# Two attentions joined with the stages behind them, a gate block moved beside attention, and ranking dealt over other slots

## The diff under test

1. The ranking's plan names `crowded` slots, in which no piece of the ranking is set as long as its deadline allows; before the first slot more pieces of chunk 1 may be done.
2. The second block of `m_z` (512 columns of `w_in`) is no longer a part of the input products: it is made beside the dilated attention, read as it is, and its Silu comes after that attention.
3. `pair_attention` takes `then`, the work behind it, and runs it in the same stage, with waits on single semaphores for the barrier. The dilated attention is joined so with the latent projections, the latent attention with the merge products, the transposes and the first output product. Four pairs of transposes now come two before that product and two inside it.

```diff
@@ -1734,6 +1734,12 @@
             score_at[c] = max(ready + 1, read_at[c - 1] + 1) if c and ready >= 0 or c > 2 else -1
             read_at[c] = even(max(score_at[c] + 2, when[c - 1]["ranked"] + 1)) if c > 1 else -2
             rank_at[c] = max(read_at[c] + 1, -1)
+        crowded = set()
+        for t in range(NT):
+            for lo, hi in ((5, 11), (47, 57)):
+                crowded.update(range(base_of(t) + lo, base_of(t) + hi))
+        crowded.update(range(3 * TILE + 5, 3 * TILE + 11))
+        crowded.update(range(8, 15))
         plan_chunk(0)
         plan_chunk(1)
         for n in range(-1, slots):
@@ -1741,6 +1747,8 @@
             if n >= 0 and c < C:
                 left, slack = pieces(c)["routed"] - at_piece, start_of[c] - ROWS - 4 - n
                 room = 1 if left <= slack else 2 if left <= 2 * slack else 3
+                if n in crowded and left + 1 <= slack:
+                    room = 0
             count = 0
             while count < room and c < C:
                 marks = pieces(c)
@@ -1748,7 +1756,7 @@
                     break
                 if at_piece == marks["exped"] and c and n < exp_at[c] + 2:
                     break
-                if n < 0 and c == 1 and at_piece == 12:
+                if n < 0 and c == 1 and at_piece == marks["routed"]:
                     break
                 at_piece += 1
                 count += 1
@@ -2786,7 +2794,7 @@
                 mod.add_weights()
             rqk.append((weights.add([(w, 0, P, KD)], i * 512, 512, 1), qT if i < 3 else kT, i % 3 * 4))
         rc = weights.add([(w, 0, P, KD)], 5120, 416, 1)
-        rmz = weights.add([(w, 0, P, KD)], 5536, 512, 2)
+        rmz = weights.add([(w, 0, P, KD)], 5536, 512, 1)
@@ -2910,15 +2918,12 @@
         def bias_of(p, t):
             both = [by_group(bias[:, 2 * p + i, :]) for i in range(2)]
             return both if t else [b[:, :, P:T] for b in both]
+        rmz_last = weights.add([(w, 0, P, KD)], 6048, 512, 1)
         rm0 = weights.add([(w, 0, P, KD)], 6560, 512, 1)
         def read_gates(act, first):
             return lambda g, t, b: act.copy(mg[:, t, (g + first) * 512:(g + first + 1) * 512], b)
-        pair_attention(4, lambda p, i, g: head(qT, p, i, g), lambda p, i, g: head(kT, p, i, g),
-                       lambda p, i, g, c: vt[:, c, g * DA_W + (2 * p + i) * DA_D:g * DA_W + (2 * p + i + 1) * DA_D],
-                       DA_G, float(DA_D) ** -0.5, bias_of, az, yaT,
-                       beside=[(rm0, lambda act, g, t, b: act.copy(mg[:, t, 0:512], b))])
+        place_of_attention = place[0]
         place[0] = at_phase
         vm = sb([P, NT, LA_W], name="la_v")
         merge_at = place[0]
...
         kr, qr = key_ropes_in.claim(1), roped.claim(1)
         last_uq, last_ukv = ruq.first + ruq.count - 1, rukv.first + rukv.count - 1
+        ends = {}
+        def beside_read(eng):
+            for run in (rmz_last, rm0):
+                n = run.first
+                for half in range(2):
+                    eng.wait_ge(bank_read[n % RING][half].sem, n // RING + 1)
...
         def tensor(pe):
-            product(pe, [(ruq, "tokens", lambda k: latT[:, k, :], None), (rukv, "tokens", lambda k: latT[:, 2, :], None)])
+            pe.wait_ge(biased.sem, ends["biased"])
+            pe.wait_ge(copied.sem, ends["copied"])
+            beside_read(pe)
+            for n in range(ruq.first, ruq.first + ruq.count):
+                pe.wait_ge(landed[n % RING].sem, (n // RING + 1) * 32)
+                for t in range(NT):
+                    pe.wait_ge(bank_read[n % RING][t].sem, n // RING)
+                    if 2 * (n % RING) + t == 1:
+                        pe.wait_ge(gated.sem, ends["gated"])
+                    for o, l, r, first, end in half_products(bank(n % RING, t), ruq, n % RING, t, "tokens",
+                                                             lambda k: latT[:, k, :], None):
+                        last = pe.matmul(o, l, r, start=first, stop=end)
+                    last.then_inc(half_done[t].sem, 1)
+            pe.wait_ge(gated.sem, ends["gated"])
+            product(pe, [(rukv, "tokens", lambda k: latT[:, 2, :], None)])
             pe.wait_ge(key_ropes_in.sem, kr + 1)
             for half in range(2):
@@ -2975,6 +3008,10 @@
         def scalar(act):
             load_latent(act)
+            beside_read(act)
+            act.activation(mz[:, 4:KD, :], mz[:, 4:KD, :], ACT.Silu)
+            act.wait_ge(gated.sem, ends["gated"])
             read_out(act, 0, ruq, read_q(act.copy, 0))
             read_out(act, 0, rukv, split(act.copy, 0))
             read_out(act, 1, rukv, split(act.copy, 1))
@@ -2997,45 +3034,110 @@
             ins.then_inc(roped.sem, 1)
             for j in range(len(turns)):
                 copy_turn(dve, dve.tensor_copy, j)
-        stage(tensor=tensor, scalar=scalar, vector=vector)
+        def projections(biased_all, copied_all, gated_all):
+            ends.update(biased=biased_all, copied=copied_all, gated=gated_all)
+            return dict(tensor=tensor, scalar=scalar, vector=vector)
+        place_of_projections, place[0] = place[0], place_of_attention
+        pair_attention(4, lambda p, i, g: head(qT, p, i, g), lambda p, i, g: head(kT, p, i, g),
+                       lambda p, i, g, c: vt[:, c, g * DA_W + (2 * p + i) * DA_D:g * DA_W + (2 * p + i + 1) * DA_D],
+                       DA_G, float(DA_D) ** -0.5, bias_of, az, yaT,
+                       beside=[(rmz_last, lambda act, g, half, b: act.copy(mz[:, 4 + 2 * half:6 + 2 * half, :], two(b)),
+                                "features", four),
+                               (rm0, lambda act, g, t, b: act.copy(mg[:, t, 0:512], b), "tokens", None)],
+                       then=projections)
+        place[0] = place_of_projections
         place[0] = tokens_at
         ymT = sb([P, KD, T], name="ymT")
         rm = weights.add([(w, 0, P, KD)], 6560 + 512, 512, 3)
         mask = causal[:, :].unsqueeze(1)
-        pair_attention(KD, lambda p, i, g: qkT[:, 0, 2 * p + i, :], lambda p, i, g: qkT[:, 1, 2 * p + i, :],
-                       lambda p, i, g, c: vm[:, c, (2 * p + i) * LA_V:(2 * p + i + 1) * LA_V],
-                       1, float(LA_QK) ** -0.5, lambda p, t: [mask[:, :, (1 - t) * P:T]] * 2, mz, ymT,
...
+        mT = nc.alloc_sbuf_tensor_at(f"mergedT_{layer}", [P, KD, T], F32, offset=merge_at)
         ra = weights.add([(a["w_out_a_2"][layer], 0, P, 4)], 0, 512, 2)
         rb = weights.add([(a["w_out_b_2"][layer], 0, P, KD)], 0, 512, 2)
         ro = weights.add([(a["w_o_2"][layer], 0, P, KD)], 0, 512, 2)
-        gated = to_dve.claim(1)
-        def tensor(pe):
-            product(pe, [(ra, "tokens", lambda k: yaT[:, k, :], None), (rb, "tokens", lambda k: ymT[:, k, :], None)])
-        def scalar(act):
-            act.activation(mg[:, :, :], mg[:, :, :], ACT.Sigmoid).then_inc(to_dve.sem, 1)
-        def vector(dve):
-            dve.wait_ge(to_dve.sem, gated + 1)
-            read_both(dve, ra, lambda g, t, b: dve.tensor_tensor(
-                mg[:, t, at(g, 512)], mg[:, t, at(g, 512)], b, ALU.mult))
-            def add_gated(g, t, b):
-                gated_b = mg[:, t, D + g * 512:D + (g + 1) * 512]
-                chains["vector"](dve.tensor_tensor(gated_b, gated_b, b, ALU.mult))
-                return dve.tensor_tensor(mg[:, t, at(g, 512)], mg[:, t, at(g, 512)], gated_b, ALU.add)
-            read_both(dve, rb, add_gated)
-        stage(tensor=tensor, vector=vector, scalar=scalar)
-        transpose_stage([(lambda t, c=c: mg[:, t, c * P:(c + 1) * P], mT[:, c, :]) for c in range(KD)])
+        turn_banks = (6, 7, 2 * (rb.first % RING), 2 * (rb.first % RING) + 1)
+        def merge(biased_all, copied_all, gated_all):
+            gated_gates = to_dve.claim(1)
+            m0, mo0 = moved.claim(4), moved_out.claim(4)
+            def gates_read(eng):
+                for n in range(rm.first, rm.first + rm.count):
+                    for half in range(2):
+                        eng.wait_ge(bank_read[n % RING][half].sem, n // RING + 1)
+            def merge_products(pe, run, operand):
+                for n in range(run.first, run.first + run.count):
+                    pe.wait_ge(landed[n % RING].sem, (n // RING + 1) * 32)
+                    for t in range(NT):
+                        pe.wait_ge(bank_read[n % RING][t].sem, n // RING)
+                        if 2 * (n % RING) + t == 1:
+                            pe.wait_ge(gated.sem, gated_all)
+                        for o, l, r, first, end in half_products(bank(n % RING, t), run, n % RING, t, "tokens", operand, None):
+                            last = pe.matmul(o, l, r, start=first, stop=end)
+                        last.then_inc(half_done[t].sem, 1)
+            def turn_merged(pe, pair):
+                for n in (rb.first + pair // 2,):
+                    for t in range(NT):
+                        pe.wait_ge(bank_read[n % RING][t].sem, n // RING + 1)
```

(81 more changed lines are left out.)

## What the kernel has to compute

```python
def peer_ffn(x, w_q, subkeys, u_tab, v_tab):       # blocks of 128 tokens
    q = (xb @ w_q).reshape(n, PEER_HEADS, 2, PEER_HALF)
    s = jnp.einsum('nhpc,pkc->nhpk', q, sk)
    sv, si = lax.top_k(s, PEER_TOPK)
    cand = sv[:, :, 0, :, None] + sv[:, :, 1, None, :]
    fv, fi = lax.top_k(cand.reshape(n, PEER_HEADS, PEER_TOPK * PEER_TOPK), PEER_TOPK)
...
    u = u_tab[eid]
    act = jax.nn.gelu(jnp.einsum('nhkd,nd->nhk', u, xb))
    return jnp.einsum('nhk,nhkd->nd', gw * act, v_tab[eid])

def hybrid_layer(...):
    h = rms_norm(x, norm_g) * (1 + scale[:, None]) + shift[:, None]
    a_qkv, a_z, m_cq, m_ckv, m_kr, m_z, merge = jnp.split(h @ w_in, SPLIT_IDX, axis=-1)
    y_a = dilated_mixer(a_qkv, rel_bias) * jax.nn.silu(a_z)
    y_m = mla_mixer(m_cq, m_ckv, m_kr, ...) * jax.nn.silu(m_z)
    g_a, g_m = jnp.split(jax.nn.sigmoid(merge), 2, axis=-1)
    merged = g_a * (y_a @ w_out_a) + g_m * (y_m @ w_out_b)
    return x + gate[:, None] * (merged @ w_o)
```

## Baseline

| | |
|---|---|
| median of 3 runs | 2493.41 us (2490.81 to 2495.82) |
| profiled execution, its own time / its span | 2492.5 / 2490.7 us |
| TensorE (PE) busy | 2006.0 us, 81% |
| VectorE (DVE) busy | 1375.6 us, 55% |
| ScalarE (ACT) busy | 714.9 us, 29% |
| expert rows gathered (queue 0) | 536.90 MB, 52.3% of 16 DMA engines' span |
| DMA rate at 600 to 640 us | 420 GB/s |

### Its profile

The page is one execution under the profiler, slowest core; times in us unless marked ns, Lnnn a source line. Parts: engine busy times, 40 slices in busy tenths (PEclk is TensorE's granted clock), DMA queues, the critical chain, the costliest instruction groups (busy, mean ns, idle before and its releaser), DMA issues. The chain is left out here.

```text
span 2490.7 us, 27989 instructions
## 1 busy us (share of the span) xinstructions
PE 2006.0 (81%) x10245; PEld 1051.2 (42%) x10245; DVE 1375.6 (55%) x3398; ACT 714.9 (29%) x2051; POOL 594.7 (24%) x529
## 2 busy tenths in 40 slices
PE   8998787556877865877866666669998999999998
PEld 5665343111432421442421111126875544886544
DVE  4556855777885468777468875442425422013433
ACT  1132423333363223363223333220024310014230
POOL 0001433454333334433334444410000000000000
PEclk9999898877988887998877778789999999999999
DMA  7636999999999999999999999975732243440431
GB/s 246 228 120 229 397 410 411 420 421 421 418 419 390 419 418 419 416 418 380 418 412 421 421 419 420 420 314 196 278 111 102 72 169 105 169 163 19 159 107 63
DMA packets 187476, 744.44 MB, mean 299 GB/s; under 512 B 26358, under 2 KB 45838, under 8 KB 121800
## 3 DMA queue, kind: packets, MB, share of 16 engines
q0 software_dynamic: 73728, 536.90, 52.3%
q1 hardware_dynamic: 100628, 201.82, 22.7%
q10 hardware_dynamic: 12984, 3.94, 0.7%
HBM read 741.49 MB, written 1.12 MB: 298 GB/s over the span
## 5 line engine op out<-in xcount | busy, mean ns | idle before, releaser
L2134 PE MATMUL psum<-expert_rows,coefs_on_diagonal 64*64 64x512 f32 x4096 | 671.0, 765 | 420.0 <-ACT coefs_on_diagonal L2551 419.7
L2234 DVE SCALAR_TENSOR_TENSOR expert_rows<-expert_rows,x 128x1024 f32<-128x1024 f32 x512 | 627.1, 1225 | 422.1 <-DMA expert_rows<-in_peer_uv,expert_ids 411.1
L2722 POOL DMA_INDIRECT expert_rows<-in_peer_uv,expert_ids x512 | 590.2, 1153 | 1044.9 <-PE psum L2134 782.3
L2134 PEld LDWEIGHTS psum<-expert_rows,coefs_on_diagonal 64*64 64x64 f32 x4096 | 146.3, 157 | 798.4 <-ACT coefs_on_diagonal L2551 605.1
L322 PE MATMUL psum<-xT,ring 128*128 128x256 f32 (+2 forms) x1472 | 323.1, 381 | 2.1 <-DMA ring<-in_mlstm_w_in 2.1
L2541 ACT ACTIVATE gelu_dots<-dots 128x2 f32<-128x2 f32 x256 | 52.1, 203 | 887.7 <-DVE expert_rows L2234 884.5
L322 PEld LDWEIGHTS psum<-xT,ring 128*128 128x128 f32 (+2 forms) x1472 | 268.8, 183 | 59.0 <-issue 13.2
L2551 ACT ACTIVATE coefs_on_diagonal<-ident,coefs 128x128 f32<-128x128 f32 x512 | 177.5, 393 | 8.3
L1807 PEld LDWEIGHTS psum<-xT,ring 128*128 128x128 f32 (+1 forms) x1088 | 131.5, 185 | 78.2 <-issue 78.2
L1807 PE MATMUL psum<-xT,ring 128*128 128x128 f32 (+1 forms) x1088 | 150.7, 290 | 0.0
L2544 ACT ACTIVATE coefs<-gelu_dots,gate_weights 128x1 f32<-128x1 f32 x512 | 123.0, 287 | 8.4
(11 more groups left out here) (438 smaller groups left out, 2017.1 us busy)
## 6 DMA issues: line engine op xcount, KB each, us to landing
ring<-in_w_in SPq DMA_DIRECT2D x64, 1024.0 KB
ring<-in_peer_w_q SPq DMA_DIRECT2D x24, 1024.0 KB
first_modulation_weights<-in_w_ada SPq DMA_DIRECT2D x12, 1024.0 KB, 7.4
ring<-in_mlstm_w_in SPq DMA_DIRECT2D x16, 768.0 KB
ring<-in_w_out SPq DMA_DIRECT2D x12, 1024.0 KB
ring<-in_w_ada SPq DMA_DIRECT2D x12, 1024.0 KB
expert_rows<-in_peer_uv,expert_ids POOLq DMA_INDIRECT x512
ring<-in_rglru_w_in SPq DMA_DIRECT2D x8, 1024.0 KB
```

The source lines that it names most:

```text
L2134: last = pe.matmul(psum[64 * half:64 * half + 64, 2 * t + m, :], diag[tokens, n % DIAGS, tokens], rows[tokens, at_, D + half * 512:D + (ha ...
L2234: dve.scalar_tensor_tensor(out=rows[:, at_, 0:D], in0=rows[:, at_, 0:D], scalar=1.0, in1=x[:, n // TILE % NT, :], op0=ALU.mult, op1=ALU.mu ...
L2722: pool_.indirect_dma_start(out=rows[:, n % ROWS, :], out_offset=None, in_=table, in_offset=bass.IndirectOffsetOnAxis(ap=ids[:, at_:at_ + 1 ...
```

## A guess before measuring

DMA engines were taken to bound the expert stage, TensorE the second block. 7 us from the ranking plus 11 us from the second block (5.6 per layer) made 18 us off 2493.4: 2476 us, with 2467 to 2487 8 times in 10.

## Timing with the edit

About level: a run takes 0.42% less time than it did.

The changed kernel took 2483.98 us (median of 6 runs, 2478.87 to 2487.13) against 2493.22 us (2490.81 to 2495.82): a ratio of 0.9958, 95% interval 0.9945 to 0.9971, which is 10.5 us less (7.2 to 13.7). The prediction was 2476 us, 17 us less.

What follows compares the result with a forecast made beforehand.

Steps and rivals of the forecast that it cites:

- The second block is bound by TensorE, so a moved product wins only the holes it fills: Dilated attention: the moved 13.8 us gate block fills 1.7 us of row-maxima waits and about 1 us of shorter ones.
- the further 1 us of short holes: Dilated attention: shorter TensorE waits, estimated at about 1 us per layer, that the moved gate block would fill.
- The two joined boundaries give 0.9 us for each layer: Ends of the dilated and latent attentions: joining the stages wins most of 1.1 us, counted as 0.9 per layer.
- The merge gives 2.3 us for each layer: Merge: waits of 1.6 and 1.4 us before transposes and output product shrink to 0.7 us, winning 2.3 per layer.
- both join terms: Second block: 0.9 us for the two joined boundaries and 2.3 us for the merge, in each layer.
- ScalarE's additional Silu pass costs 0.3 us for each layer: Second block: an added Silu pass and an Exp table load ahead of the latent attention cost 0.3 us per layer.
- About 10 us of transfer time were lost where VectorE took over, and 7 of them come back: Expert stage, 720 to 800 and 1120 to 1160 us: moving ranking off crowded slots regains 7 of about 10 us.
- The rival: Postponed ranking starves transfers some 10 us more and larger attention adds ScalarE waits: 2500 us; slower given chance 0.05.

## Review

### Why the prediction was right in direction and too large

The kernel became 10.5 us faster (ratio 0.9958, 0.9945 to 0.9971), and the main cause is the second block: with its changes alone, the ranking's plan put back, the kernel was 9.2 us faster (6.5 to 12.0). The plan of the ranking alone gave 3.2 us (0.7 to 6.0). In the traces, the stretch from the last gather to the last product takes 842.1 to 847.1 us with the old second block, and 836.2 and 837.9 us with the new one. The forecast was 11 us for the second block and 7 for the ranking, 18 us, which from 2493.4 us is 2475.4; 2476 us was stated.

- *The second block is bound by TensorE, so a moved product wins only the holes it fills*: held, but 2.7 us for each layer were too many. In the second layer the gate block leaves 13.8 us in the input products and makes the dilated attention 11.9 us longer; 1.9 us remain. The wait for the row maxima, 1.7 us in three places, vanished from TensorE's waits; the further 1 us of short holes was estimated from no row, and only 0.2 us of it came. In the first layer only 0.5 us remains in the trace with the block moved alone, since TensorE's granted clock fell to half (0.50) at the end of the attention there, which cost 1.7 us. With the block moved alone the kernel was 2.2 us faster (0 to 4.5).
- *The two joined boundaries give 0.9 us for each layer*: they gave 0.65 + 0.64 = 1.29 us, more than forecast.
- *The merge gives 2.3 us for each layer*: this term was wrong; it gave 0.78 us. With the stages joined and the gate block left in its old place the kernel was 3.5 us faster (1.2 to 5.5), where both join terms together would have been 6.4 for two layers. The 3.0 us of waiting at the two barriers, ahead of the transposes and of the output product, were not shrunk to 0.7 us but turned into waits for VectorE. The timeline of the kernel after at the merge of the first layer:

```profile
2044.32 1.04 PE L3095 MATMUL psum<-ident,merge_gates 128*128 128x128 f32 x8
...
2044.52 0.69 DVE L3131 TENSOR_TENSOR merge_gates<-merge_gates,psum 128x512 f32<-128x512 f32 x1 [5.45 <-PE psum L3084]
2045.25 0.69 DVE L3132 TENSOR_TENSOR merge_gates<-merge_gates 128x512 f32<-128x512 f32 x1
2045.86 1.28 DVE L3137 COPY mergedT<-psum 128x512 f32<-128x512 f32 x2
2046.68 3.67 PE L3165 MATMUL psum<-ring,mergedT 128*128 128x512 f32 x8 [1.32 <-DVE mergedT L3137]
2050.19 1.04 PE L3095 MATMUL psum<-ident,merge_gates 128*128 128x128 f32 x8
...
2051.58 3.70 PE L3165 MATMUL psum<-ring,mergedT 128*128 128x512 f32 x8 [0.35 <-DVE mergedT L3137]
```

  The first two pairs of transposes need only gates that are long done, and are made at once. But their copies stand on VectorE behind the gating of the last product, two passes of 0.69 us that start only when that product ends. So TensorE waits 1.32 us, then 0.35 us for the third pair and 0.3 us more, 2.0 of the former 3.0.
- *ScalarE's additional Silu pass costs 0.3 us for each layer*: no loss shows. In the second layer of the kernel after:

```profile
2302.52 1.28 ACT L3012 ACT_TABLE_LOAD   x1 [0.51 <-issue]
2303.82 1.06 ACT L3012 ACTIVATE silu_mz<-silu_mz 128x1024 f32<-128x1024 f32 x1
...
2305.82 0.48 ACT L2994 COPY la_q_or_k<-psum 128x384 f32<-128x384 f32 x1 [0.94 <-PE psum L2972]
```

  TensorE makes the last weighted sums to 2304.24 meanwhile; the first read of a projection, at 2305.82, had waited 0.94 us for TensorE, not the reverse. The Exp table load ahead of the latent attention, 1.28 us too, shows no loss either: the first layer's latent attention takes 67.35 us with it, and 67.34 us in the kernel with the joins alone, which has no such load. The Trainium skill, "ScalarE: Activation LUTs", section "What ACT_TABLE_LOAD costs", gives about 1283 ns for one load; the trace agrees. The drain of about 1380 ns that it adds to a switch of tables is not seen here: the Silu pass begins 0.02 us after the load ends.
- *About 10 us of transfer time were lost where VectorE took over, and 7 of them come back*: this step failed; the ranking's plan alone gave 3.2 us. The rates were read rightly, 359 GB/s at 1120 to 1160 us, and the change raised it to 418. But the time was not lost there. In that stretch VectorE was late while landed rows stood in the ring of 9 buffers; when its extra work ended it caught up at its own pace (8 slots in 16.3 us, 1130.92 to 1147.20 us). Without the lag it waits for the rows instead (1.93 us at the second dot product). With that one window alone, slot 312's dot product came 5.8 us earlier than in the traces with the old plan, slot 320's 0.8 us and the last one's 0.0 us. What the whole plan is worth is 2.5 and 5.1 us at the end of the stage in two traces. With its start alone, where the ranking of the second head is finished ahead of the first slot, the last dot product came 1.6 us earlier in one trace. The rest lies between slots 36 and 304 and was not taken apart; the other dip, at 720 to 800 us, was not tried alone.
- The rival, that postponed ranking starves the transfers by 10 us more and that the larger attention waits for ScalarE, did not occur: the ranking's plan alone was no loss, and TensorE's waits for ScalarE's copies of the transposed probabilities are 2.5 us in five places of the first layer, before and after.

### What to carry to other kernels

A dip in the DMA rate is lost time only if the stage can't make it up (here the dip to 359 GB/s was filled to 408, and the last dot product came 0.0 us earlier): with a ring of buffers behind it, follow the start of the consumer's instructions past the dip, and count what is still there many slots later. A barrier that is taken away leaves the work that stood behind it: price a join by the queue of the engine that must answer next, here two passes and a copy on VectorE, and not by the wait that vanishes. Work moved beside a bound engine's other work is worth about the named waits it fills (1.9 us for 1.7 here), and less where the clock falls.

### What the runs showed of the hardware that I had not expected

TensorE's granted clock can fall within an attention, in one layer or execution and not in another. The kernel after, first layer, end of the dilated attention, in stretches of 2 us (start:end, length, busy us of PE, PEld, DVE, ACT and POOL, PEclk, DMA share, GB/s):

```profile
1896.00:1898.00 2.00, 1.54 (x13) 1.07 (x10) 0.83 (x4) 1.09 (x2) 0.00 (x0) 1.00 0.00 0
1898.00:1900.00 2.00, 0.78 (x5) 0.51 (x7) 0.00 (x0) 1.65 (x4) 0.00 (x0) 0.97 0.00 0
1900.00:1902.00 2.00, 2.00 (x14) 1.33 (x12) 0.00 (x0) 1.99 (x2) 0.00 (x0) 0.50 0.68 260
1902.00:1904.00 2.00, 2.00 (x16) 1.31 (x13) 0.36 (x2) 0.06 (x1) 0.00 (x0) 0.68 0.04 10
```

After waits of 0.45, 0.65 and 0.57 us for copies the clock fell to half, the 1.2 GHz of its two levels, and the 24 records of the last weighted sums took 3.85 us where the second layer's took 2.17. The kernel before has the same three waits there, and its clock stayed at 1.00. The last weighted sums of the first layer, in the kernel after and in the kernel before:

```profile
1899.73 3.85 PE L3386 MATMUL psum<-probT,da_v 128*64 128x256 f32 x24 [0.57 <-ACT probT L3462]
```

```profile
1901.65 2.17 PE L3272 MATMUL psum<-probT,da_v 128*64 128x256 f32 x24 [0.57 <-ACT probT L3348]
```

All eight traces have these three waits in both layers, and the 24 records took 3.6 to 3.9 us in five of the sixteen places, 2.17 us in the others. With the gate block moved they were slow in the first layer in three traces of three, and in the second in one; with the block in its old place in one trace of five, and in the second layer in none. Whether the moved block brings the fall is not shown by so few. The Trainium skill, "TensorE: Matmul & The Clock Gate", part "The HAM clock gate", has only two levels for the clock, half and full, and says that the point at which it rises differs from run to run. The rows agree with the two levels (0.50 and 1.00), and here the falls differ from trace to trace. One fall costs 1.5 to 1.7 us, the size of a whole term of this sum, so a stage length of one execution is safe only where it repeats in others.
